# Fewer VectorE instructions and a new order of work in the scan loop of a hybrid S5 and attention layer

**Trace summary.** One profiled execution on the slowest core, in us unless ns is written; L12 is line 12 of the kernel. 1 busy time (PEld: TensorE's weight loads), 2 busy tenths in 40 slices (PEclk: granted clock), 3 DMA queues, 4 the chain that ended last, 5 costly groups with the idle time before them and its releaser, 6 DMA issues.

```text
span 447.7 us, 11873 instructions; the slowest of 8 cores (436.2 to 447.7 us)
## 1 busy us (share of the span) xinstructions
PE 358.6 (80%) x5202; PEld 285.3 (64%) x5202; DVE 368.7 (82%) x582; ACT 130.9 (29%) x300; POOL 37.8 (8%) x24
## 2 busy tenths in 40 slices
PE   0897789899787659964989798999977197989874
PEld 0444455368555547754989697984467197889873
DVE  6889866994599999999989969979995998874552
ACT  5574779501253223350212212211021212100001
POOL 6000000000033633510000000000000000000000
PEclk9998899999968979978799889999999589989986
DMA  7997100598872433377598998888989999997960
GB/s 194 325 314 235 47 1 0 168 286 268 267 250 102 142 113 124 99 224 245 183 321 251 291 278 287 281 277 268 299 284 329 284 310 303 281 276 285 285 204 26
DMA packets 28360, 100.85 MB, mean 225 GB/s; under 512 B 3532, under 2 KB 4428, under 8 KB 27796
## 3 DMA queue, kind: packets, MB, share of 16 engines
q1 hardware_dynamic: 28308, 100.09, 69.3%
HBM read 96.82 MB, written 3.25 MB: 224 GB/s over the span
## 4 chain that ended last, share of the span: by engine, by line
PE 30%; DMA 29%; DVE 17%; issue 12%; ACT 6%; POOL 4%; SPq 2%; DVEq 0%; POOLq 0%; ACTq 0%
DMA raw<-in_slabs 29%; PE ps L1278 17%; POOL raw L459 4%; DVE raw L774 4%; PE ps L1326 3%; PE ps L1266 2%; PE ps L1371 2%; PE ps L1466 1%; ACT x_stage L493 1%; DVE mem_x L784 1%; ACT own_s L479 1%; SPq L354 1%; PE ps L1519 1%; PE ps L1479 1%; PE ps L1480 1%
## 5 line engine op out<-in xcount | busy, mean ns | idle before, releaser
L774 DVE TENSOR_TENSOR raw<-raw 128x1024 f16<-128x1024 f32 x132 | 172.8, 1375 | 26.7 <-DMA raw<-in_slabs 26.6
L1326 PE MATMUL ps<-raw,hH 128*128 128x512 bf16 (+3 forms) x160 | 53.4, 403 | 17.0 <-DVE raw L774 12.4
L459 POOL TENSOR_TENSOR raw<-raw 128x1024 f16<-128x1024 f32 x16 | 30.3, 1897 | 156.1 <-DVE a_sub L969 119.3
L1326 PEld LDWEIGHTS ps<-raw,hH 128*128 128x128 f16 (+1 forms) x160 | 16.6, 103 | 38.3 <-issue 15.2
L1278 PE MATMUL ps<-xH,raw 128*128 128x72 f16 x640 | 34.0, 201 | 7.9 <-DVE xL L1190 4.8
L1278 PEld LDWEIGHTS ps<-xH,raw 128*128 128x128 bf16 (+1 forms) x640 | 33.3, 102 | 8.1 <-DVE xL L1190 5.0
L1278 PE MATMUL ps<-oH,raw 128*128 128x72 f16 x384 | 24.9, 207 | 13.2 <-POOL raw L459 12.2
L1278 PE MATMUL ps<-xL,raw 128*128 128x72 f16 x320 | 33.5, 201 | 0.9 <-issue 0.9
L1278 PE MATMUL ps<-fH,raw 128*128 128x72 bf16 x384 | 29.2, 205 | 4.8 <-DVE raw L774 4.8
L1278 PEld LDWEIGHTS ps<-xL,raw 128*128 128x128 bf16 x320 | 31.9, 102 | 1.4 <-issue 1.4
L1278 PEld LDWEIGHTS ps<-oH,raw 128*128 128x128 bf16 (+1 forms) x384 | 22.2, 106 | 15.8 <-POOL raw L459 7.9
(11 more groups left out here) (310 smaller groups left out, 831.2 us busy)
## 6 DMA issues: line engine op xcount, KB each, us to landing
raw<-in_slabs SPq DMA_DIRECT2D x164, 512.0 KB, 5.7
x_stage<-in_x_tiles SPq DMA_DIRECT2D x4, 512.0 KB, 8.2
u_tok<-in_x_rows SPq DMA_DIRECT2D x3, 512.0 KB, 5.8
rows<-in_x_rows SPq DMA_DIRECT2D x2, 512.0 KB
mem_x<-in_mem_tiles SPq DMA_DIRECT2D x2, 512.0 KB, 7.6
smk<-in_mem_k SPq DMA_DIRECT2D x1, 1024.0 KB, 8.6
smv<-in_mem_v SPq DMA_DIRECT2D x1, 1024.0 KB, 9.6
out_mem_k_new<-mkT SPq DMA_DIRECT2D x1, 1024.0 KB, 9.4
```

The source lines that it names most:

```text
L459: g.tensor_tensor(low(t), raw[SLOT[t]][:], high(t), ALU.subtract).then_inc(low_pool, 1)
L774: v.tensor_tensor(low(t), raw[SLOT[t]][:], high(t), ALU.subtract).then_inc(low_dve, 1)
L1326: last = mm(out[:, half], x[:, k], w[:, c], start=(k == 0 and p == 0), stop=(k == KT - 1 and p == 2))
```

**Timings so far.**

| what | us |
|---|---|
| median of 3 runs | 453.59 |
| the profiled execution's own time | 449.52 |
| its span on the slowest core | 447.7 |
| DVE busy (82% of the span) | 368.7 |
| PE busy (80%) | 358.6 |
| first product of the loop, start | 127.13 |
| last sum of the loop, end | 194.90 |
| scaling of the scores by the softmax's sum, in the loop, on DVE | 1.96 |
| `brought` in the loop, start to end | 189.75 to 192.26 |
| `ch_wide` done, PE starts its products with it | 212.34 |

**Reference program.**

```python
def layer_forward(x, lp, mem_kv, ssm_h, win_kv):
    h = rmsnorm(x, lp['norm_mix_pre'])
    z = h @ lp['w_in']
    u, q, k, v, g_s, g_a = jnp.split(z, [OFF_Q, OFF_K, OFF_V, OFF_GS, OFF_GA], axis=-1)
    ...
    # state: h[t] = abar * h[t-1] + bbar @ u[t], 64 groups x 64 complex states, 16 channels a group
    # att: softmax(q k - alibi, with a sink) v over the own chunk and the window
    mixed = jax.nn.sigmoid(g_s) * (y_ssm @ lp['p_ssm']) + jax.nn.sigmoid(g_a) * (att @ lp['p_att'])
    x = x + rmsnorm(mixed @ lp['w_out'], lp['norm_mix_post'])
    h = rmsnorm(x, lp['norm_x_pre'])
    x = x + rmsnorm(cross_attention(h, mem_kv[0], mem_kv[1], lp['w_xq'], lp['w_xo']), lp['norm_x_post'])
    h = rmsnorm(x, lp['norm_ff_pre'])
    x = x + rmsnorm(jnp.square(jax.nn.relu(h @ lp['w_ff1'])) @ lp['w_ff2'], lp['norm_ff_post'])
```

**Change tried.** Per round one product instruction writes both parts of bbar (128x640 in place of two of 128x320), and one reduction sums it. `brought`, the copies of `a_sub` and one scan step stand ahead of the wait for the keys, one more scan step ahead of the scores; the scan steps of the loop move up by one round. The scores are scaled by ScalarE, one of nine blocks at a time. A gate slab is multiplied one round later than before, so that one more is left behind the loop. The state that enters the own chunk is a product of all five slots with weights, a sum over parts and a reduction over slots, in place of three steps one after the other; GpSimd prepares the weights ahead of the loop.

```diff
-GATES_LAST = 15
+GATES_LAST = 14
...
-        bbar, c_wide, o = row(o, ("bbar", [P, 2, PAIRS, 16]), ("c_wide", [P, 2, PAIRS, 32]))
+        bbar_r, c_wide, o = row(o, ("bbar", [P, PAIRS, 2, 16]), ("c_wide", [P, 2, PAIRS, 32]))
...
+            def product(to, x, y_):
+
+                g.tensor_tensor(p_temp[:, 0], x[0], y_[0], ALU.mult)
+                g.tensor_tensor(p_temp[:, 1], x[1], y_[1], ALU.mult)
+                g.tensor_tensor(p_temp[:, 2], x[0], y_[1], ALU.mult)
+                seq(g.tensor_tensor(p_temp[:, 3], x[1], y_[0], ALU.mult))
+                g.tensor_tensor(weight[:, 0, :, to], p_temp[:, 0], p_temp[:, 1], ALU.subtract)
+                return g.tensor_tensor(weight[:, 1, :, to], p_temp[:, 2], p_temp[:, 3], ALU.add)
...
+                if kind == "powers" and 15 <= i < 24:
+                    if i == 15:
+                        act.wait_ge(den_ready, 1)
+                    s_.activation(sc[:, i - 15], sc[:, i - 15], ACT.Copy, scale=den[:, i - 15:i - 14]).then_inc(prob_ready, 1)
...
             seq(local(3))
...
+            brought()
+            for c in range(2):
+                v.tensor_copy(a_sub[:, :, c], powers[:, c, :, 1:SUB + 1].rearrange("p r t -> p t r"))
+            v.tensor_scalar(a_sub[:, :, 2], powers[:, 1, :, 1:SUB + 1].rearrange("p r t -> p t r"), -1.0, None, ALU.mult)
+            seq(local(4))
             for j in range(2):
                 dve.wait_ge(slab_done, SLAB["K", j] + 1)
...
             lows(SLAB["Q", 7] + 1)
-            seq(local(4))
+            seq(local(5))
...
             def over_channels(o2_):
                 dve.wait_ge(m_read, o2_ + 1)
-                for c in range(2):
-                    last = v.tensor_reduce(r_b[:, c, 2 * o2_:2 * o2_ + 2].rearrange("p j c i -> p j (c i)"), mb[o2_ % 2][c][:], AX.X, ALU.add)
-                last.then_inc(m_sum, 1)
+                v.tensor_reduce(r_b[:, 2 * o2_:2 * o2_ + 2].rearrange("p j c i s -> p (j c i s)"), mb[o2_ % 2][:].rearrange("p j c g k -> p (j c g) k"),
+                                AX.X, ALU.add).then_inc(m_sum, 1)
...
-                seq(v.reciprocal(den[:], den[:]))
-                v.tensor_tensor(sc[:], sc[:], den[:].unsqueeze(2).broadcast_to([P, 9, KEYS]), ALU.mult).then_inc(prob_ready, 1)
+                v.reciprocal(den[:], den[:]).then_inc(den_ready, 1)
...
-                for c in range(2):
-                    b2 = bbar[:, c, 2 * o:2 * o + 2].unsqueeze(2).broadcast_to([P, 2, 2 * SLOTS, 16])
-                    last = v.tensor_tensor(mb[o % 2][c][:], sums, b2, ALU.mult)
-                last.then_inc(m_read, 1)
+                v.tensor_tensor(mb[o % 2][:], sums.rearrange("p j c (g k) -> p j c g k", k=16),
+                                bbar_r[:, 2 * o:2 * o + 2].unsqueeze(3).broadcast_to([P, 2, 2, 2 * SLOTS, 16]), ALU.mult).then_inc(m_read, 1)
...
-                if o < 3:
-                    last = local(5 + o)
-                elif o < 7:
+                if o < 2:
+                    last = local(6 + o)
+                elif o < 6:
...
-            times(own_start, h_part[:, :, :, 4], powers[:, 0, :, CH], powers[:, 1, :, CH])
-            tt(own_start, own_start, h_part[:, :, :, 2], ALU.add)
-            for i in (1, 0):
-                times(own_start, own_start, a_pow[:, 0], a_pow[:, 1])
-                tt(own_start, own_start, h_part[:, :, :, i], ALU.add)
...
+                for c, dst in enumerate((by_re, by_im)):
+                    last = v.tensor_tensor(dst, h_part[:], weight[:, c].unsqueeze(1).broadcast_to([P, 2, PAIRS, SLOTS]), ALU.mult)
+                seq(last)
+                v.tensor_tensor(by_re[:, 0], by_re[:, 0], by_im[:, 1], ALU.subtract)
+                seq(v.tensor_tensor(by_re[:, 1], by_re[:, 1], by_im[:, 0], ALU.add))
+                seq(v.tensor_reduce(own_start, by_re, AX.X, ALU.add))
...
-                if r % 2 == 1 and r >= 3:
-                    gate_tile(r // 2 - 1)
+                if r % 2 == 1 and r >= 5:
+                    gate_tile(r // 2 - 2)
```

More of the change, by code:

```diff
@@ L213, in build @@
             ("sinks", [P, 9]), ("pick", [P, CORES + 1]), ("pow_core", [P, 2, PAIRS]), ("h_part", [P, 2, PAIRS, SLOTS]))
+        bbar = bbar_r[:].rearrange("p r c k -> p c r k")
+        weight = disc[:, 0:2 * SLOTS].rearrange("p n r -> p (n r)").rearrange("p (c r s) -> p c r s", c=2, s=SLOTS)
+        p_temp = disc[:, 2 * SLOTS:2 * SLOTS + 4]
         tn0, tn1, tn2, q_smp, o = row(U_OWN, ("turned0", [P, 2, P]), ("turned1", [P, 2, P]), ("turned2", [P, 2, P]),
@@ L221, in build @@
             SQ0, ("scores", [P, 9, KEYS]), ("pt0", [P, 2, P]), ("pt1", [P, 2, P]), ("pt2", [P, 2, P]),
-            ("r_b", [P, 2, PAIRS, 2, SLOTS]))
+            ("r_b", [P, PAIRS, 2, 2, SLOTS]))
         own_n, _ = at(SQ0, "own_n", full)
@@ L225, in build @@
         ch_tmp, _ = at(U_OWN, "ch_tmp", [P, 2, PAIRS, 16])
-        mb00, mb01, mb10, mb11, c_part, o = row(o, *[(f"mb{i}", [P, 2, 2 * SLOTS, 16]) for i in range(4)],
-                                                ("c_part", [P, 2, PAIRS, 16]))
+        mb0, mb1, c_part, o = row(o, *[(f"mb{i}", [P, 2, 2, 2 * SLOTS, 16]) for i in range(2)], ("c_part", [P, 2, PAIRS, 16]))
         assert o <= A_END, (o, A_END)
-        pt, turned, mb = [pt0, pt1, pt2], [tn0, tn1, tn2], [[mb00, mb01], [mb10, mb11]]
+        pt, turned, mb = [pt0, pt1, pt2], [tn0, tn1, tn2], [mb0, mb1]
         mx0, mx1, msq, MEM_X_END = row(PS0, ("mem_x0", [P, KT, P]), ("mem_x1", [P, KT, P]), ("mem_sq", [P, KT, P]))
@@ L285, in build @@
         (const_ready, o_ready, sq_ready, ss_ps, root_ready, h_full, h_high, h_low, u_ps, u_cp, dt_ready, angle_ready, trig_ready, tabs_clear, c_part_ready,
-         bbar_ready, c_ready, b_ready, bt_ps, bt_cp, ut_ps, ut_cp, bu_ps, bu_cp, p_ready, turn_ps, turn_cp, m_ps, m_read, m_sum, own_done, smp_done, carries_done, fixed, sc_read, quiet,
+         bbar_ready, c_ready, b_ready, bt_ps, bt_cp, ut_ps, ut_cp, bu_ps, bu_cp, p_ready, turn_ps, turn_cp, m_ps, m_read, m_sum, own_done, weight_ready, smp_done, carries_done, fixed, sc_read, quiet,
          ch_ready, hp_ready, inject_ready, y_ps) = map(sem, (
@@ L289, in build @@
              "angle_ready", "trig_ready", "tabs_clear", "c_part_ready", "bbar_ready", "c_ready", "b_ready", "bt_ps", "bt_cp", "ut_ps", "ut_cp", "bu_ps", "bu_cp",
-             "p_ready", "turn_ps", "turn_cp", "m_ps", "m_read", "m_sum", "own_done", "smp_done", "carries_done", "fixed", "sc_read", "quiet", "ch_ready", "hp_ready", "inject_ready", "y_ps"))
+             "p_ready", "turn_ps", "turn_cp", "m_ps", "m_read", "m_sum", "own_done", "weight_ready", "smp_done", "carries_done", "fixed", "sc_read", "quiet", "ch_ready", "hp_ready", "inject_ready", "y_ps"))
         (v_cp, gates_ready, den_ready, qs_ready, sc_ps, negm_ready, exp_ready, esink_ready, prob_ready, pv_ps, pv_cp, atth_ready, att_ready,
@@ L465, in _ @@
             g.memset(uT_pad[:], 0.0).then_inc(tabs_clear, 1)
+            pool.wait_ge(p_ready, 1)
+            for c in range(2):
+                g.memset(weight[:, c, :, 0:1], 1.0 - c)
+                g.memset(weight[:, c, :, 3:4], 0.0)
+                last = g.tensor_copy(weight[:, c, :, 1], a_pow[:, c])
+            seq(last)
[6 more added lines that the diff above has]
+                return g.tensor_tensor(weight[:, 1, :, to], p_temp[:, 2], p_temp[:, 3], ALU.add)
+            a128 = [a_pow[:, c] for c in range(2)]
+            seq(product(2 + 0, a128, a128))
+            product(4, [weight[:, c, :, 2] for c in range(2)], [powers[:, c, :, CH] for c in range(2)]).then_inc(weight_ready, 1)
             for o in range(PAIRS // 2):
@@ L986, in brought @@
                 times(start[:, 1], small[:, 3:5], pow_core[:, 0], pow_core[:, 1])
+            brought()
+            for c in range(2):
+                v.tensor_copy(a_sub[:, :, c], powers[:, c, :, 1:SUB + 1].rearrange("p r t -> p t r"))
+            v.tensor_scalar(a_sub[:, :, 2], powers[:, 1, :, 1:SUB + 1].rearrange("p r t -> p t r"), -1.0, None, ALU.mult)
+            seq(local(4))
+            for j in range(2):
+                dve.wait_ge(slab_done, SLAB["K", j] + 1)
+                v.tensor_tensor(kT[:, j], bank(TILE["K", j], KCOLS), rr_b[:], ALU.mult).then_inc(dve_emptied, 1)
+            lows(SLAB["Q", 7] + 1)
+            seq(local(5))
+            dve.wait_ge(bias_loaded, 16)
+            dve.wait_ge(sinks_loaded, 16)
+            dve.wait_ge(sc_ps, 1)
+            v.scalar_tensor_tensor(sc[:, 0:8].rearrange("p (b i) k -> p b (i k)", b=4), VIEW_SC, HD ** -0.5,
+                                   bias[:, 0:8].rearrange("p (b i) k -> p b (i k)", b=4), ALU.mult, ALU.add)
+            v.scalar_tensor_tensor(sc[:, 8], ps[:, 3, 0:KEYS], HD ** -0.5, bias[:, 8], ALU.mult, ALU.add).then_inc(sc_read, 1)
+            dve.wait_ge(sc_read, 1)
+            seq(v.tensor_reduce(mx[:], sc[:], AX.X, ALU.max))
+            tt(mx[:], mx[:], sinks[:], ALU.max)
+            v.tensor_scalar(negm[:], mx[:], -1.0, None, ALU.mult).then_inc(negm_ready, 1)
```

(50 more changed lines are left out.)

**Predicted.** VectorE's chain up to `ch_wide` was taken as the path, with TensorE nearly binding. About 6 us from the loop and 5.3 from the entering state make about 11; three quarters, 8 us, are kept: 445.5 us, range 439 to 451.

**After the run.** The edit saved 0.95% of the run time.

The changed kernel took 445.65 us in the median of 20 runs (441.28 to 450.77), the kernel before 449.04 in 20 runs (444.42 to 461.41). The ratio is 0.9905, with a 95% interval of 0.9879 to 0.9931: 4.3 us faster (449.04 x 0.0095; 3.1 to 5.4 by the interval). Some executions of either kernel fall into a slower state with a lower clock, and the ratio compares the others alone, so it is not the quotient of the two medians.

What follows compares the result with a forecast made beforehand.

Steps and rivals of the forecast that it cites:

- The merged products bring almost nothing.: Inside a loop round: GpSimd's 1.91 us subtraction outlasts the products, so a shorter product just waits longer; almost no gain.
- TensorE nearly binds and lets the loop end about 6 us earlier, not the 8.4 that VectorE loses.: Loop's end: four TensorE rounds of 5.2 us, started some 3 us earlier, less a 0.89 us slab; about 6 us gained.
- What leaves the loop counts.: VectorE's loop: scan round 2.9 us, step, `brought` 2.5 and copies 1.0 into waits, scaling 2.0 to ScalarE; 8.4 us off VectorE.
- Five instructions of at most 320 elements should take some 2.2, so 5.3 go.: Entering state behind the loop: 7.5 us before, some 2.2 us with the new instructions, 5.3 us gained.
- Three quarters of what `ch_wide` gains reaches the end.: After the state: `ch_wide` about 11 us earlier, transfers at nine tenths and buffers not all free by 11; 8 us kept.
- The way to the other side: Gates held a round longer keep ring buffers back; supply-bound remainder starts no earlier, new stalls stay: 456 us.

**Why the prediction was half right.**

The change made the kernel 4.3 us faster; 8 were forecast. The level forecast, 445.5 us, agrees with the 445.65 measured by luck: the kernel before ran at 449.04 in the larger set of runs and not at the 453.59 that the forecast started from, and the gain was about half. The main cause of the outcome: the loop of 16 rounds ends 4.75 us earlier in the median core (its last product 60.34 us after the first, 65.09 before), because VectorE has less to do in it and TensorE has a gate slab less in its last stretch. The second gain that was forecast, 5.3 us in the entering state behind the loop, mostly did not come, because TensorE's products with the scanned own tokens (`own_s`) run at that moment, with columns 256 bytes apart, and stretch VectorE's instructions.

- *The merged products bring almost nothing.* Right. GpSimd's subtraction of 1.90 us starts when VectorE's last scan instruction of a round ends, and VectorE's next scan instruction ends only after it. With merged instructions that scan instruction took 1.08 us, with the old pairs 0.95, and a scan round lasted 4.31 us either way. With the old pairs and the old steps for the state put back, the loop's last product came at 59.3 to 59.6 us on cores at the full clock, against 59.1 to 59.2: half a us at most. The Trainium skill, "SBUF — State Buffer", "Who interferes with whom", says that a VectorE instruction with two SBUF inputs contends with a GpSimd instruction that reads SBUF, and one with at most one such input, outside the two-port modes, does not. By that rule, the trace agrees: the scan instruction, with both inputs in SBUF, took 1.08 us beside GpSimd and 0.61 behind it.
- *TensorE nearly binds and lets the loop end about 6 us earlier, not the 8.4 that VectorE loses.* The number is right on cores at the full clock: 59.2 against 65.1, 5.9 us. The sum behind it was not worked out: a start some 3 us earlier and a gate slab of 0.89 make 3.9. The start came 3.0 to 3.3 us earlier on these cores (the product of round 9); the rest is that from there to the last product the kernel before took 26.3 to 26.6 us at VectorE's pace (it waited 0.45 us for TensorE in its whole loop), and the changed kernel takes 23.6 at TensorE's. For the other cores the 6 was mis-sized: where the lower clock fell into TensorE's last stretch the last product came at 60.3 to 64.2 us, and the median gained 4.75. That TensorE was the limit is shown: VectorE waited 4.6 us for it, and with the attention's probabilities turned and mixed two rounds earlier by TensorE the waits were gone and the loop ended another 3.3 to 3.5 us earlier at the full clock.
- *What leaves the loop counts.* Right. With the scaling alone put back on VectorE the last product came 1.6 to 1.9 us later at the full clock, with the scan steps alone put back 3.5 us later, with the gates alone put back 0.4 to 2.2 us later at a like clock. These do not simply add up: with the scan steps put back VectorE is the limit at the full clock, in the other two TensorE is.
- *"Five instructions of at most 320 elements should take some 2.2, so 5.3 go."* This is the step that failed: the state, from VectorE's last addition to `own_s` to the first product for `ch_wide`, went from 7.06 to 5.94 us in the median core, 1.1 in place of 5.3. Even this 1.1 is not shown to come from the new form: the cores spread from 5.0 to 8.7 us before and from 5.3 to 8.4 after, the time from that addition to `ch_wide` fell only from 12.5 to 12.1, and with the old three steps put back into the changed kernel the state took 6.0. Durations of alike instructions elsewhere in the kernel were added up, and it was not asked why the old steps were slow. The reason was in the trace of the kernel before: one instruction of 64 elements took 1.41 us in the state and others of 64 in the loop 0.22, and over the same 7 us TensorE ran its products with `own_s`. VectorE's lines of that kernel, and TensorE's below them:

```profile
191.58 0.22 DVE L973 TENSOR_TENSOR h_tmp<-small,pow_core 128x64 f32<-128x64 f32 x1
...
199.48 1.41 DVE L777 TENSOR_TENSOR h_tmp<-h_part,powers 128x64 f32<-128x64 f32 x1
```

```profile
199.53 7.07 PE L1513 MATMUL ps<-own_s,c_wide 128*32 128x72 f32 x128 [3.35 <-DVE own_s L1053]
```

With these products held back until after `ch_wide` the state took 1.95 or 1.96 us on every core; with the same products on neighbouring columns, in their old place, it took 1.95 or 1.96 as well. The estimate of 2.2 was thus right for VectorE alone. The Trainium skill, "SBUF — State Buffer", "Who interferes with whom", says that only the port pair of VectorE and GpSimd causes contention. Here the measurement decides otherwise: two subtractions of VectorE took 8.67 us beside the strided products and 2.69 without them, with GpSimd idle.

- *Three quarters of what `ch_wide` gains reaches the end.* `ch_wide` came 4.9 us earlier in the median core, not 11, and the time fell by 4.3, nearly nine tenths of it. With one profiled execution of each kernel that share cannot be told from three quarters.
- *The way to the other side*, ring buffers kept back by the later gates, did not come: from `ch_wide` to the end the cores took 231.1 us, before 229.8, and with the gates alone put back the time was no shorter (0.9959 of before, 0.9908 to 1.0009).

**What to carry to other kernels.**

Where instructions in a trace take several times what the same sizes take elsewhere, find out what runs beside them before counting on fewer of them: here the neighbour's access pattern was the cost, not the number of instructions. When work leaves the engine that bounds a loop, work out when the next engine will be ready, and move that engine's work into the rounds in which it waits; here one constant, the pair from which TensorE turns the probabilities, gave 3.3 to 3.5 us more in the loop at the full clock, though a gain in the whole time was not shown. An instruction that is shortened ahead of a lock or a wait only lengthens the wait.

**What the runs showed of the hardware.**

- TensorE reading moving columns 256 bytes apart slows VectorE: two instructions of 320 elements took 3.21 us beside it and 0.89 without it. TensorE's own 128 products took 6.80 us at a granted clock of 0.75, and with neighbouring columns 3.87 at 0.56; on core 4, at the full clock in both kernels, 8.15 against 2.34. The Trainium skill, "SBUF — State Buffer", "Door 1: The DMA port swizzle", says that SBUF is read in lines of 16 bytes and that each access which crosses to a new line pays. By that, the slower products agree. That VectorE pays too is what the runs add; why it does stays open.
- TensorE's granted clock fell in different stretches on the cores of one execution: 0.59 on one core in rounds 9 to 12, 1.00 on three others, with last products at 64.2 and 59.1 to 59.2. A stage bounded by TensorE thus ended up to 5 us apart on cores that do the same work, and the slowest core gives the time.
